# A hybrid decoder trunk on eight cores: four weight splits moved to GpSimd, and the decay's differences and exponentials re-placed in the last block

**Profiler page.** One profiled execution on the slowest core, in us unless ns is written; L12 is line 12 of the kernel. 1 busy time (PEld: TensorE's weight loads), 2 busy tenths in 40 slices (PEclk: granted clock), 3 DMA queues, 4 the chain that ended last, 5 costly groups with the idle time before them and its releaser, 6 DMA issues.

```text
span 887.5 us, 12929 instructions; the slowest of 8 cores (879.9 to 887.5 us)
## 1 busy us (share of the span) xinstructions
PE 858.2 (97%) x4732; PEld 737.0 (83%) x4732; DVE 626.4 (71%) x1128; ACT 510.0 (57%) x755; POOL 279.5 (31%) x334
## 2 busy tenths in 40 slices
PE   6899999989999999999999999999999998999996
PEld 4678888868888888888887889898898988999884
DVE  4769988548876757876759858757964837666565
ACT  6575656467555767555656554556366435445474
POOL 2537871001220000320126618824961880000001
PEclk9999999999999999999999999999999999999998
DMA  8854447785446584443473653582465244585651
GB/s 261 252 179 173 145 143 237 210 267 186 143 151 223 167 265 159 172 143 119 144 225 96 208 203 100 167 284 85 142 219 174 96 143 143 168 268 174 190 185 73
DMA packets 50895, 157.14 MB, mean 177 GB/s; under 512 B 4848, under 2 KB 13456, under 8 KB 50832
## 3 DMA queue, kind: packets, MB, share of 16 engines
q1 hardware_dynamic: 48480, 148.94, 52.0%
q10 hardware_dynamic: 2352, 7.37, 2.7%
HBM read 144.72 MB, written 11.57 MB: 176 GB/s over the span
## 4 chain that ended last, share of the span: by engine, by line
PE 82%; DMA 7%; DVE 4%; ACT 3%; issue 2%; POOL 1%; SPq 1%; ACTq 0%; DVEq 0%
PE bank L1408 24%; PE bank L1410 24%; PE bank L1409 24%; DMA lo_scratch<-w_lo 4%; PE bank L1553 3%; PE bank L1614 1%; PE bank L1587 1%; DMA xin<-in_x 1%; DMA xrows<-in_x 1%; DVE m L1237 1%; DMA w_again<-in_units 1%; PE bank L1507 1%; PE bank L1508 1%; POOL w_lo L738 1%; DVE conv_out L1167 1%
## 5 line engine op out<-in xcount | busy, mean ns | idle before, releaser
L1408 PE MATMUL bank<-h_hi,w_hi 128*128 128x512 f32 (+2 forms) x920 | 337.4, 367 | 3.9 <-DVE pf L1303 2.5
L1410 PE MATMUL bank<-h_hi,w_lo 128*128 128x512 f32 (+2 forms) x920 | 330.6, 359 | 0.0
L1409 PE MATMUL bank<-h_lo,w_hi 128*128 128x512 f32 (+2 forms) x920 | 330.1, 359 | 0.0
L738 POOL TENSOR_TENSOR w_lo<-w_raw,w_hi 128x256 fp32r<-128x256 f32 x272 | 231.8, 884 | 218.5 <-ACT w_hi L784 218.1
L1408 PEld LDWEIGHTS bank<-h_hi,w_hi 128*128 128x128 f32 x920 | 175.2, 190 | 28.6 <-DVE pf L1303 3.0
L1410 PEld LDWEIGHTS bank<-h_hi,w_lo 128*128 128x128 f32 x920 | 175.1, 190 | 26.1
L1409 PEld LDWEIGHTS bank<-h_lo,w_hi 128*128 128x128 f32 x920 | 175.2, 190 | 22.8
L1167 DVE SCALAR_TENSOR_TENSOR conv_out<-cbuf,par,conv_out 128x512 f32<-128x512 f32 x160 | 128.0, 800 | 83.6 <-ACT conv_out L873 78.5
L784 ACT ACTIVATE w_hi<-w_raw 128x1024 fp32r<-128x1024 f32 x114 | 119.8, 1057 | 64.6 <-DMA w_raw<-in_units 64.2
L747 POOL TENSOR_TENSOR h_lo<-xch,h_hi 128x256 fp32r<-128x256 f32 x48 | 42.5, 904 | 236.2 <-ACT h_hi L819 236.2
L879 ACT ACTIVATE conv_out<-conv_out,par 128x512 f32<-128x512 f32 x80 | 57.7, 722 | 80.0 <-DVE conv_out L1171 79.8
(11 more groups left out here) (235 smaller groups left out, 1282.8 us busy)
## 6 DMA issues: line engine op xcount, KB each, us to landing
w_raw<-in_units SPq DMA_DIRECT2D x114, 512.0 KB, 3.8
w_again<-in_units SPq DMA_DIRECT2D x60, 512.0 KB, 3.8
w_lo<-lo_scratch SPq DMA_DIRECT2D x60, 512.0 KB, 5.0
lo_scratch<-w_lo SPq DMA_DIRECT2D x20, 512.0 KB, 5.8
xch<-in_x_channels SPq DMA_DIRECT2D x12, 512.0 KB, 10.7
xrows<-in_x ACTq DMA_DIRECT2D x12, 512.0 KB, 7.0
m<-acs_scratch SPq DMA_DIRECT2D x8, 512.0 KB, 7.6
xin<-in_x SPq DMA_DIRECT2D x4, 512.0 KB, 6.4
```

The lines of the kernel that those rows point to most:

```text
L738: last = pool.tensor_tensor(w_lo[s][:, part], w_raw[s][:, part], w_hi[s][:, part].bitcast(F32), ALU.subtract)
L1408: pe.matmul(dst, lh, rh, start=start, stop=False)
L1409: pe.matmul(dst, lh, rl, start=False, stop=False)
L1410: return pe.matmul(dst, ll, rh, start=False, stop=stop)
```

**Old kernel.**

- time, median of 3 runs: 890.76 us
- span of the profiled execution, slowest core: 887.5 us (cores 879.9 to 887.5)
- TensorE matmul busy: 858.2 us, 97%
- VectorE busy: 626.4 us, 71%
- ScalarE busy: 510.0 us, 57%
- GpSimd busy: 279.5 us, 31%
- GpSimd's quarter of a unit's low part (L738): 884 ns, x272
- VectorE's whole low part (L1056): 1225 ns, x46
- ScalarE's high part (L784): 1057 ns, x114 from w_raw
- TensorE waits for the pooled difference pf (L1303): 2.5 us

**Task.**

```python
h = rms_norm(x, norm_g)                       # x (1, 2048, 1024)
z, xbc, dt_raw, u, z_pool, g_a, g_b = split(h @ w_in)
xbc = silu(causal_depthwise_conv(xbc, conv_w, conv_b))
x_ssm, b_ssm, c_ssm = split(xbc)              # 2048, 4*128, 4*128 channels
dt = softplus(dt_raw + dt_bias)
# branch A: state-space scan in chunks of 128 tokens, 4 groups of 8 heads
a_cs = cumsum(dt * a_neg)                     # inside a chunk
seg = a_cs[l] - a_cs[s]                       # masked to s <= l
m = (c_ssm @ b_ssm.T) * exp(seg)              # the decay's exponentials
y = m @ (x_ssm * dt) + (c_ssm @ prev_state) * exp(a_cs) + x_ssm * d_skip
y_a = group_rms_norm(y * silu(z))
# branch B: trailing means over 2, 4, 8, 16 tokens minus the token, then a map
y_b = causal_multiscale_pool(u, ...) * silu(z_pool)
merged = sigmoid(g_a) * (y_a @ w_branch_a) + sigmoid(g_b) * (y_b @ w_branch_b)
x = x + merged @ w_out
x = x + sigmoid(rms_norm(x) @ w_ple_gate) * (p @ w_ple_up)
return rms_norm(x, final_g)
```

**Change tried.** In group 0 of the last block the exponentials of the decay (`seg_exp`) move from behind the last x tile to behind the unit ("z", 0, 0), and so behind the last tile's SiLU in ScalarE's order. The differences of the next group (`seg`) are placed one half behind ("z", g, 1) and one behind ("z", g, 2), and its exponentials right behind the unit ("z", g, 3), ahead of the split and of z's SiLU there. The low parts of ("ga", 0), ("gb", 0), ("ga", 1) and ("gb", 1) are made by GpSimd, in four quarters each, and no longer by VectorE.

```diff
@@ make_schedule
             put(tile[1], ("seg", 0, 0))
             put(tile[2], ("seg", 0, 1))
-            put(tile[3], *[("seg_exp", 0, c) for c in range(OC)])
+            put(("z", 0, 0), *[("seg_exp", 0, c) for c in range(OC)])
...
         if g + 1 < GROUPS:
             if g:
                 put(tile["C"], ("rows", g + 1))
-            put(("z", g, 2), *[(kind, g + 1, c) for kind in ("seg", "seg_exp") for c in range(OC)])
+            put(("z", g, 1), ("seg", g + 1, 0))
+            put(("z", g, 2), ("seg", g + 1, 1))
+            put_before(("z", g, 3), *[("seg_exp", g + 1, c) for c in range(OC)])
...
@@ def late(k)
-    return k >= UNIT["ga", 0]
+    return k >= UNIT["wb", 0]
```

**Predicted.** The prediction took TensorE, busy 97% of the span, to bound the kernel. Its terms, -4.3 us at the gates, +3.1 us for group 0's waits and +0.7 us for its clock, gave -0.5 us: 890.2 us, range 887.0 to 892.6.

**Outcome.** Run time went up by 0.65%.

The changed kernel is slower: its ratio to the kernel before is 1.0065, with a 95% interval of 1.0042 to 1.0089, some 5.8 us (3.7 to 7.9 us) of the 890.57 us that the kernel before took beside it. The forecast was 890.2 us with a range to 892.6.

The account below looks back on a forecast made before the run.

Parts of the forecast that it names:

- The gain at the gates: Last block's gates: splits on GpSimd stay ahead of TensorE; 2.04 us wait and 2.2 us more go, -4.3 us.
- The late exponentials: Group 0, last block: they free the SiLU TensorE waited 1.18 us for, but VectorE's product waits 1.9 us.
- The half of the differences: Group 0: 2.6 us ahead of the state update, which had 0.8 us slack; y_off and y_diag start 3.8 us later.
- The clock: Group 0: a gap of about 2 us can lower the clock there, +0.7 us on average.
- The waits of 0.32 and 0.39 us behind the SiLU: Group 0: waits of 0.7 us for a SiLU and a low part vanish, leaving +3.1 us.
- strongest way to the slower side: GpSimd's splits come late for the gates and the clock falls in group 0, about 893 us; chance of slower 0.16.
- groups 1 and 2 keep their order: Last block: groups 1 and 2 keep their order on every engine; no term in the sum.

**Why the prediction was wrong.**

**The main cause.** In group 0 of the last block, the first half of the next group's differences (eight instructions of the decay, a_cs[l] - a_cs[s]) was put ahead of the state update on VectorE. TensorE needs that update for y_off, the product of C with the state. In the kernel before, the first state was ready 0.84 us and the second 0.05 us before TensorE came for it. With this half ahead of the update TensorE waited 4.06 to 4.09 us on every core, and its granted clock stood at 0.50 for 13.6 us on four cores and 3.4 us on the other four. With only this half put back behind the state update, the ratio to the kernel before went from 1.0065 to 0.9972: 8.3 us. Everything else in the change together is a gain of 0.28%.

**The gain at the gates: right.** The forecast was that four splits on GpSimd, at 884 ns a quarter, would still be ahead of TensorE, and that the waits of 2.04 and 0.50 us at the first two gates and the low clock between them would go, -4.3 us. The stretch from group 3's C x B matmul to the first wb unit became 4.4 to 6.0 us shorter by core, most where the second wait had been 2 us, and a kernel with only the four splits moved took 884.56 us, ratio 0.9944, -5.0 us.

**The late exponentials: right in kind, with one term off.** VectorE's product was to wait 1.9 us for them, and it waited 1.90 us. The SiLU was to be early enough to save TensorE its wait of 1.18 us. It saved only 0.30 us: 0.88 us remained. With the exponentials out of its way, ScalarE made the high part of the next weights earlier, so GpSimd's split fell beside the last tile's convolution, whose three long steps took 2.32 (two) and 1.11 us where they had taken 1.54 and 0.75 us; with the exponentials put back ahead of the SiLU they took 1.54 and 0.75 us again. TensorE then also waited 1.63 us for xdd, the weighted x of the last tile, behind the late product. The exponentials alone cost 2.5 us against the splits alone (0.9972 against 0.9944).

**The half of the differences: the step that failed is its size.** The prediction saw that it stands ahead of the state update and delays y_off. It took 2.6 us for it, half of 5.19 us for sixteen instructions, a mean of two kinds. In that row of the kernel before, only the first two instructions ran beside GpSimd's splits (core 1; the first of these rows is the part of the sixteen that began before 492 us):

```profile
490.67 1.51 DVE L1237 SCALAR_TENSOR_TENSOR m<-m,tok_acs,cap 128x128 f32<-128x128 f32 x2
...
480.32 11.71 POOL L738 TENSOR_TENSOR w_lo<-w_raw,w_hi 128x256 fp32r<-128x256 f32 x12 [7.50 <-ACT w_hi L784]
```

They took 1.51 us, 0.7 us or more each, and the other fourteen, behind the splits' end at 492.03 us, some 3.7 us, 0.26 us each. At the new place nearly all eight ran beside GpSimd and took 5.38 us. With GpSimd held back until they were done they took 2.18 us, the wait for the state fell from 4.08 to 0.9 us, and the time from 1.0065 to 0.9982 of the kernel before. The forecast had the second matmul of y_off, and with it y_diag (the product of m with x), 3.8 us later, measured from the end of the matmuls ahead of the SiLU wait; its own terms, 1.9 + 2.6 - 0.8 us, add up to 3.7. On core 0 the second came 6.7 us later: 498.79 - 482.55 = 16.2 us, where the kernel before had 490.80 - 481.24 = 9.6 us. The second state itself was ready 6.3 us later; the rest is the first matmul of y_off at the low clock.

By the Trainium skill, SBUF — State Buffer, section "Who interferes with whom", "A DVE instruction with two SBUF inputs contends with a GpSimd instruction that reads SBUF". The differences read m and cap from SBUF, the splits read both of their inputs there, and this case's 5.38 against 2.18 us agrees.

**The clock: the second step that failed, and the term with the largest miss.** The prediction allowed 0.7 us for a fall of the clock behind a gap of 2 us. The gap was 4.08 us, and with it the granted clock was 0.50, the level of 1.2 GHz, for 13.6 us on cores 0 to 3 (12.6 us of them behind the wait on core 0) and for 3.4 us on cores 4 to 7 (on core 4, 2 x 0.13 x 2 us in a stretch of 2 us at 0.87 and 2 x 0.36 x 4 us in one of 4 us at 0.64); y_diag alone took 6.92 us on core 0 and 3.68 us on core 1 of the kernel before. In group 0 (from its first C x B matmul to group 1's) of cores 0 to 3, 10.5 us longer, the waits account for 4.7 us (0.88 + 1.63 + 4.08 us, where there had been 1.18 + 0.32 + 0.39 us), and the 5.8 us left go with the clock; on cores 4 to 7, 6.4 us longer, 1.7 us are left. Group 0 took 78.7 us on the first die and 74.6 us on the second, with equal waits, so the long stretch cost 4.1 us more than the short one. The kernel's time is that of the slowest core, which lay on the first die. With GpSimd held back the wait for the state was 0.9 us, the longest of the others there 1.6 us, and the clock stayed at 1.00 on all cores. With the exponentials put back a wait of 3.3 us was left, and the fall of the clock with it, for 3.4 to 13.6 us, and group 0 took 72.0 to 77.2 us by core.

By the Trainium skill, TensorE: Matmul & The Clock Gate, section "What's actually happening", the array's clock is at half rate by default and activity releases it. The rows agree in that TensorE waited ahead of each fall, also at the gates of the kernel before (0.58 behind a 2.04 us wait).

**The sum.** On core 0: +10.5 us in group 0 (78.7 - 68.2) and -4.4 us at the gates is +6.1 us, for a measured +5.8 us (3.7 to 7.9). On the other cores of its die the gates gave -4.5 to -6.0 us. On the second die it is +6.4 us (74.6 - 68.2) and -4.5 to -5.8 us. The forecast had +3.8 us for group 0, 3.1 of it for waits and 0.7 for the clock, and -4.3 us. The waits of 0.32 and 0.39 us behind the SiLU did vanish, as it said. That GpSimd's splits would come late for the gates, which the prediction named in its strongest way to the slower side, did not happen; the fall of the clock in group 0, named beside it, did. That groups 1 and 2 keep their order, and with it their length, held.

**What to carry to other kernels.**

A row whose count merges instructions run beside another engine and alone has no usable mean: before moving one, split the row where the neighbour's work ends, and price it by what it will run beside at the new place. Before putting work ahead of a producer on an in-order engine, look at how long the consumer's data is ready before it is read; here the two states were ready 0.84 and 0.05 us before TensorE came. On eight cores the slowest sets the time, so price a wait of some microseconds on a full TensorE with a long stretch of low clock behind it, not with a mean: the trace of the kernel before shows only 3.4 us of it on each core, at the gates, and the changed kernel showed 13.6 us.

**What was not expected of the hardware.**

- Behind the same wait of 4.08 us, the granted clock stood at 0.50 for 13.6 us on all four cores of one die and for 3.4 us on all four of the other, with TensorE at the same work. What chooses between them was not tried, and it is not the die alone: in the kernel with the exponentials put back, behind the same wait of 3.3 us, it was 3.4 us on core 0, 10.2 us on core 1 and 13.6 us on cores 2 and 3, all of one die.
- A wait of 2.04 us at the gates lowered the clock on all eight cores; waits of 1.63 us in group 0 did not (granted clock 1.00 from 484 to 488 us and from 488 to 492 us around it), and neither did one of 2.23 us on core 7 of the kernel with the exponentials put back. So the length of a wait does not alone decide it.
- A VectorE instruction of 128x128 that takes 0.27 us alone took 0.67 us beside GpSimd's split, 2.5 times as long, while GpSimd's eight quarters took 5.85 us, 0.73 us each, and its quickest quarter in the whole kernel took 0.72 us: VectorE bore the price here. Beside VectorE's other work, with GpSimd held back, the same eight quarters took 7.67 us.
- Beside GpSimd's splits, the state's product with the decay, both of whose inputs are in SBUF, took 1.22 us, and 0.68 us without them; the addition behind it, which reads one input from PSUM, took 0.69 us in both cases (core 6 with the half of the differences put back, core 0 of the changed kernel).
